# Scores of two attention heads issued together in the two row halves of TensorE's array

## The diff under test

A new helper score_pair issues the scores of heads h and h+1 together: it claims two banks, then issues the 128-column product of both heads, then the 256-column product of both. It is used for dsa and for both halves of moba, at the even heads only; at an odd head TensorE's list has no scores any more. fox keeps score_T. The rotation has three banks: 4, 5 and 1 in the dsa part (i = 10 to 17), 4, 5 and 1 in moba up to i = 7, and 4, 5 and 7 from i = 8 to i = 17. From i = 18 it is 4 and 5 again. The lists of VectorE, ScalarE and GpSimd keep their instructions and order; only bank numbers change in them.

```diff
--- before.py
+++ after.py
@@ -730,6 +730,17 @@
                     mm(b[:, P:384], qf(h)[:, P:S], kf(h)[:, 0:S], True, True).then_inc(of(full, "s", G[name][h]), 1)
                 return f
 
+            def score_pair(name, qf, kf):
+
+                def f(h):
+                    hs = (h, h + 1)
+                    b2 = [take("s", G[name][g]) for g in hs]
+                    for b, g in zip(b2, hs):
+                        mm(b[:, 0:P], qf(g)[:, 0:P], kf(g)[:, 0:P], True, True)
+                    for b, g in zip(b2, hs):
+                        mm(b[:, P:384], qf(g)[:, P:S], kf(g)[:, 0:S], True, True).then_inc(of(full, "s", G[name][g]), 1)
+                return f
+
             def value_T(name, nh, dv, vals, bt, ptb):
 
                 def f(h):
@@ -869,7 +880,7 @@
                     emptied(q, n, i)
             half = [slice(64 * (h % 2), 64 * (h % 2) + 64) for h in range(8)]
             score = [score_T("fox", lambda h: fqT[0:66, h // 4, h % 4, :], lambda h: fkT[0:66, h, :]),
-                     score_T("dsa", lambda h: dqT[half[h], h // 2, :], lambda h: dkT[half[h], h // 2, :])]
+                     score_pair("dsa", lambda h: dqT[half[h], h // 2, :], lambda h: dkT[half[h], h // 2, :])]
             value = [value_pair("fox", (0, 1), lambda h, t: big1[:, t, 1024 + h * 64:1088 + h * 64], ptb1),
                      value_pair("dsa", (0, 1), lambda h, t: dv[:, t, h * 64:h * 64 + 64], ptb1)]
 
@@ -888,12 +899,15 @@
                 if i == 8:
                     rotation[:] = [4, 5]
                 if i == 10:
+                    rotation[:] = [4, 5, 1]
                     next(outp)
                     for n in ("dqT", "dkT"):
                         emptied(q, n, 0)
                         emptied(q, n, 1)
+                if i == 18:
+                    rotation[:] = [4, 5]
                 h = head_at.get(i)
-                if h is not None:
+                if h is not None and (h < 8 or h % 2 == 0):
                     score[h // 8](h % 8)
                 next(proj, None)
                 h = head_at.get(i - 2)
@@ -973,19 +987,23 @@
             proj = chain(odd(3, (2, 3)), odd(4, (6, 7)), odd(5, (2, 3)))
             next(proj)
             moba_in(0)
-            score = [score_T(f"moba{g}", lambda h, g=g: qT2[half[h], 4 * g + h // 2, :],
+            score = [score_pair(f"moba{g}", lambda h, g=g: qT2[half[h], 4 * g + h // 2, :],
                              lambda h, g=g: kT2[half[h], 4 * g + h // 2, :]) for g in range(2)]
             value = [value_pair(f"moba{g}", (6 * g, 6 * g + 1),
                                 lambda h, t, g=g: big2[:, t, 2048 + 512 * g + h * 64:2112 + 512 * g + h * 64], ptb2)
                      for g in range(2)]
-            rotation[:] = [4, 5]
+            rotation[:] = [4, 5, 1]
             outp = out_steps((1, "out"), c_outo, range(8), 8, tiles(mh2, range(8)), tiles(ml2, range(8)),
                              mixed("moba0", "moba1"), (2, 3, 0, 1), mixed_high(4))
             for i in range(21):
+                if i == 8:
+                    rotation[:] = [4, 5, 7]
+                if i == 18:
+                    rotation[:] = [4, 5]
                 if i == 10:
                     moba_in(1)
                 h = head_at.get(i)
-                if h is not None:
+                if h is not None and h % 2 == 0:
                     score[h // 8](h % 8)
                 next(proj, None)
                 h = head_at.get(i - 2)
```

## The program it belongs to

```
layer 0:  proj = rmsnorm(x) @ w_in_even
          fox  (8 heads): softmax(q k^T / 8 + decay, causal) @ v
          dsa  (8 heads): softmax(q k^T / 8, the 64 keys chosen by the index) @ v
          x += concat(fox, dsa) @ w_out_even;   x += conv_glu_ffn(rmsnorm(x))
layer 1:  proj = rmsnorm(x) @ w_in_odd
          moba (16 heads; with 256 tokens one block, so plain causal): softmax(q k^T / 8, causal) @ v
          x += moba @ w_out_odd;                x += conv_glu_ffn(rmsnorm(x))
then:     a block of 8 latent-attention heads and 4 mLSTM heads, a mixture of 32 experts,
          a gated embedding and the last rmsnorm
```

## Baseline

| | |
|---|---|
| device time, three runs | 1072.55, 1072.99, 1076.62 us |
| median | 1072.99 us |
| the profiled execution, first to last instruction (span) | 1068.8 us |
| own device time of the profiled execution | not given beside its span; the median less the span is 4.2 us |
| PE busy | 1021.6 us, 96% of the span |
| DVE busy, ACT busy | 630.5 us (59%), 534.3 us (50%) |
| mean granted TensorE clock | 0.990 |
| loop of layer 0, dsa part | about 106 to 131 us from the start of the span |
| loop of layer 1 | about 368 to 440 us |

### Its profile

The page is one execution under the profiler, slowest core; times in us unless marked ns, Lnnn a source line. Parts: engine busy times, 40 slices in busy tenths (PEclk is TensorE's granted clock), DMA queues, the critical chain, the costliest instruction groups (busy, mean ns, idle before and its releaser), DMA issues.

```text
span 1068.8 us, 15373 instructions
## 1 busy us (share of the span) xinstructions
PE 1021.6 (96%) x6023; PEld 785.0 (73%) x6023; DVE 630.5 (59%) x1242; ACT 534.3 (50%) x941; POOL 86.5 (8%) x98
## 2 busy tenths in 40 slices
PE   6999899999999999999999999997979999999977
PEld 5776599999888876799999888775755454545435
DVE  4777678888646566678888547668642121212156
ACT  6667665555536456565555437756522121212155
POOL 0100002112000211001211002100000000000000
PEclk9999999999999999999999999999989999999999
DMA  8824255654655433356565563154549999999931
GB/s 278 308 95 142 80 158 161 195 197 160 200 194 192 161 119 119 118 160 195 160 197 198 181 188 116 54 164 172 183 140 411 409 409 409 409 409 409 405 114 40
DMA packets 112672, 224.62 MB, mean 210 GB/s; under 512 B 10559, under 2 KB 65234, under 8 KB 112594
## 3 DMA queue, kind: packets, MB, share of 16 engines
q1 hardware_dynamic: 112434, 223.04, 59.2%
q10 hardware_dynamic: 160, 0.53, 0.1%
HBM read 222.50 MB, written 1.05 MB: 209 GB/s over the span
## 4 chain that ended last, share of the span: by engine, by line
PE 87%; DVE 7%; ACT 3%; issue 1%; SPq 1%; DMA 1%; DVEq 0%; ACTq 0%
PE ps L543 83%; PE ps L547 4%; DVE wl L1872 1%; DVE smb L1886 1%; SPq L2777 1%; DMA ring<-in_w_in_even_dram 1%; DVE xs L1872 1%; ACT hh L1336 0%; DVE smb L1872 0%; ACT wh L1339 0%; ACT xh L1339 0%; SPq L2774 0%; DVE pb L1877 0%; DVE hl L1882 0%; ACT xg L1336 0%
## 5 line engine op out<-in xcount | busy, mean ns | idle before, releaser
L1872 DVE TENSOR_TENSOR wl<-ring,wh 128x1024 fp32r<-128x1024 f32 (+3 forms) x212 | 278.6, 1323 | 131.9 <-ACT wh L1339 130.7
L1339 ACT ACTIVATE wh<-ring 128x1024 fp32r<-128x1024 f32 (+3 forms) x212 | 222.6, 1052 | 147.7 <-PE ps L543 143.3
L543 PE MATMUL ps<-hh,wh 128*128 128x256 f32 x768 | 219.2, 286 | 1.4 <-DVE sA L1872 1.0
L543 PE MATMUL ps<-hh,wl 128*128 128x256 f32 x768 | 217.2, 284 | 0.0
L543 PE MATMUL ps<-hl,wh 128*128 128x256 f32 x768 | 215.5, 284 | 0.0
L543 PEld LDWEIGHTS ps<-hh,wh 128*128 128x128 f32 x768 | 147.9, 193 | 3.2 <-issue 1.4
L543 PEld LDWEIGHTS ps<-hh,wl 128*128 128x128 f32 x768 | 147.9, 193 | 0.0
L543 PEld LDWEIGHTS ps<-hl,wh 128*128 128x128 f32 x768 | 146.9, 193 | 0.3
L543 PE MATMUL ps<-ring,xg 128*64 128x512 f32 x320 | 85.5, 595 | 0.0
L543 PE MATMUL ps<-wh,hh 128*128 128x512 f32 (+3 forms) x192 | 79.3, 413 | 3.6 <-DVE wl L1872 3.5
L2725 POOL TENSOR_TENSOR fs<-fs,rt 128x256 f32<-128x256 f32 x44 | 52.5, 1212 | 368.3 <-ACT fs L1336 368.3
(11 more groups left out here) (287 smaller groups left out, 1691.7 us busy)
## 6 DMA issues: line engine op xcount, KB each, us to landing
ring<-in_w_up_dram SPq DMA_DIRECT2D x88, 512.0 KB, 4.7
ring<-in_w_down_dram SPq DMA_DIRECT2D x22, 1024.0 KB, 5.0
ring<-in_w_gate_e_dram SPq DMA_DIRECT2D x40, 512.0 KB, 7.7
ring<-in_w_up_e_dram SPq DMA_DIRECT2D x40, 512.0 KB, 9.0
ringx<-in_w_down_e_dram SPq DMA_DIRECT2D x16, 1024.0 KB, 8.4
ring<-in_w_down_e_dram SPq DMA_DIRECT2D x16, 1024.0 KB, 9.8
ring<-in_w_in_odd_dram SPq DMA_DIRECT2D x12, 1024.0 KB, 5.1
ringx<-in_w_gate_e_dram SPq DMA_DIRECT2D x24, 512.0 KB, 9.8
```

The costliest lines, as they stand in the source:

```text
L543: return e.matmul(o, l, r, start=start, stop=stop)
L1339: return e.activation(o, i, ACT.Copy)
L1872: return e.tensor_tensor(o, a, b, op)
```

## On the chip

New time over old: 0.9902, so faster.

The changed kernel took 1062.14 us (median of 4 runs, 1059.17 to 1067.12) beside 1074.49 us for the kernel before. The ratio is 0.9902, with a 95% interval from 0.9876 to 0.9927. By these two ratios the change makes the kernel 0.8 to 1.0% faster.

The account below looks back on a forecast made before the run. The prediction took PE, busy 96% of the span, as the bound, except where it waits for the softmax. Terms -3.5 - 2.1 - 1.8 = -7.4 us gave 1072.99 - 7.4 = 1065.6 us, range 1062.8 to 1068.8 us.

Parts of the forecast that it names:

- Rivals 3 and 5: Pairs: heads do not overlap in the new order, about 1072 us, chance 0.04; matmuls in strict order, 1066.8 us, chance 0.02.
- Heads 0 to 7 of moba: Layer 1: four odd heads' scores removed, two at 0.93 and two at 0.83 us, no PE waits; -3.5 us.
- Heads 8 to 15 of moba: Layer 1: -0.9 us for head 9's score and -1.2 us from head 10's score on, in all -2.1 us.
- T: Layer 1: start of head 10's score; head 14's transposes were forecast 16.9 us later, against 18.12 us before.
- the two links: Softmax: score's start to its maxima 0.95 us; maxima of one head to transposes of the head before 1.81 us.
- half of DVE's wait of 1.67 us: Layer 1, before head 14's maxima: half this wait counted as won, making 8.16 us from head 13's maxima to head 14's transposes 7.3.
- Layer 0: The dsa part: nothing won up to 113 us, then DVE limits the gain; -1.8 us.
- rival 1: Both loops: PE's time alone counts, 9.5 us gained (2.6 in layer 0), 1063.5 us; chance 0.13.
- the 0.97 us that head 11's score was to free: Layer 0, dense part after 113 us: this score moves into an idle stretch, so heads 12 and 13's scores start at 115.28 us.
- rival 2: Softmax chain takes more back: layer 0 gives 0.5, moba heads 8 to 15 0.9; -4.9 us, 1068.1 us; chance 0.14.
- The wait that I declared harmless: Layer 0, bank 5 shared by transposes of heads 13 and 14: costs nothing unless ACT is over 1 us later.
- Rival 4: TensorE's clock falls at new idle stretches of about 1.5 us in both layers; loses 16 us, 1081.6 us; chance 0.04.

Follow-up runs that it names:

- b1_old_order: The changed kernel, but within a pair both products of the even head come before both of the odd head; one execution, 1060.41 us.
- b3_same_half: The changed kernel, but a pair's second member repeats the even head's scores in the same row half, odd heads' scores left out; one execution, 1065.39 us.
- a4_banks: The kernel before, scores one head at a time, with only the new rotation over three banks; one execution, 1069.78 us.
- c2_act_only: The changed kernel, with the probabilities of the even heads of dsa scaled on ACT instead of DVE; one execution, 1068.46 us.
- a2_layer0: The change in layer 0's dsa part alone, layer 1 as in the kernel before; ratio 0.9983 of before.
- b5_before_fill: The kernel before, with the output projection's products ahead of the transposes from i = 12 (layer 0) and 13 (layer 1); one execution, 1067.44 us.
- b2_two_banks: The changed kernel with pairs, but the rotation keeps its two banks (4 and 5) everywhere; one execution, 1069.48 us.
- second session: The changed kernel unaltered, timed again in 6 runs beside the kernel before; ratio 0.9916.
- a3_layer1: The change in layer 1 alone, layer 0's dsa part as in the kernel before; ratio 0.9944 of before.
- a1_repeat: The changed kernel once more, unaltered, beside the kernel before; ratio 0.9916 (6 runs).

## Looking back

### Why the prediction was right

**Overlap.** Each pair costs 0.93 us at full clock, as read from the one pair of before. b1_old_order and b3_same_half show the cause: the row halves, whatever the order. Rivals 3 and 5 are out.

**Heads 0 to 7 of moba.** Forecast -3.5, measured -3.83 us, in every profile with the pairs in two halves (within 0.03 us). The term that was too small is a score between big products: 0.93 us in the sum, 1.06 us when I set the same products of before and after beside each other, at heads 1 and 3 alike; behind values it is 0.85 us for 0.83 us. In the rows of before:

```profile
417.05 0.50 PE L543 MATMUL ps<-wh,hh 128*128 128x512 f32 x1
417.38 0.39 PE L543 MATMUL ps<-wl,hh 128*128 128x512 f32 x1
417.61 0.39 PE L543 MATMUL ps<-wh,hl 128*128 128x512 f32 x1
```

The step behind the first big product is 0.33 us, not 0.23 us: 0.10 us more are paid after the row at which I had stopped counting. Twice 1.06 and twice 0.85 us make 3.8 us. These 0.10 us are not the row halves' own: behind transposes, which fill the array, the step is 0.32 us as well:

```profile
378.69 0.48 PE L543 MATMUL ps<-wh,hh 128*128 128x512 f32 x1
379.01 0.39 PE L543 MATMUL ps<-wl,hh 128*128 128x512 f32 x1
```

**Heads 8 to 15 of moba.** Forecast -2.1, measured -2.52 us. From T on, 18.12 us became 428.74 - 412.03 = 16.71 us, where the sum had 16.9 (its own terms, T + 9.5 and 7.3 us, give 16.8); head 9's score gave 1.08 us where the sum had 0.9, the same step missed. The sum also counts the wait of 422.24 us before as one for the softmax; it was for bank 4, and the third bank alone is worth 0.50 us here (a4_banks). The transposes of head 9 came at T + 2.76 us (414.79), to the hundredth what the two links gave. The next pair came at T + 4.63, forecast T + 4.7. The weak part is the end, where I gave back half of DVE's wait of 1.67 us. The rows of DVE after:

```profile
418.86 0.17 DVE L1916 RECIPROCAL rsi<-rs 128x2 f32<-128x2 f32 x1 [0.27 <-ACT pb L1354]
...
421.25 0.28 DVE L1904 CUSTOM_DVE_ANT_0 smb<-ps,cst 128x128 f32<-128x128 f32 x1
...
423.56 0.29 DVE L1904 CUSTOM_DVE_ANT_0 smb<-ps,cst 128x128 f32<-128x128 f32 x1 [1.28 <-PE ps L543]
```

The maxima of head 13 came at T + 9.22 (forecast 9.5), and from there to the transposes of head 14 it took 7.49 us (forecast 7.3). But the wait before the maxima of head 14 did not lose its reason: it is still 1.28 us long and still for the score. It gave back 0.39 us, not 0.84 us. That the end came out within 0.2 us is luck in part; where the rest of it was won is not shown.

**Layer 0.** Forecast -1.8, measured -1.63 us between two profiles with a fall, but 0.93 us without one. PE waits 0.56 and 1.49 us for DVE, at 118.29 and 125.72 us, where the sum had 0.6 us at 118.04 and a wait ending at 125.6. By PE's time alone it would have been 2.6 us, so rival 1 fails in this stage. The step that does not hold is the first one: the 0.97 us that head 11's score was to free in the dense part behind. That stretch looked dense because the clock was at 0.50 there; without a fall PE waits 0.86 us at the transposes of head 9 and head 12's score comes no earlier than in the old code. The later steps of the sum (0.8 us) hold: 0.94 us in both cases. I had taken the fall for a property of this place, so the agreement of 1.63 with 1.8 us is luck of the execution profiled, and 0.93 us is nearer to rival 2's 0.5 us for this stage. The wait that I declared harmless, bank 5 for heads 13 and 14, is harmless in the changed kernel and decides once ACT is later (c2_act_only).

**The clock.** Rival 4 did not come. Neither the 1.36 us in layer 1 nor the 1.49 us in layer 0 was followed by a fall in either profile of the changed kernel. Falls elsewhere are in the kernel before as well; the one in layer 1 (a2_layer0) came in the old code, and the one in the tail, which the profile of before does not have, came in b5_before_fill as well, which has no new pairs (1.09 us). The idea is not refuted for longer waits: a4_banks, with a wait of 2.40 us at 110.73 us, and b2_two_banks, with 1.93 and 2.14 us at 109.43 and 112.50 us, have the long falls (0.66 from 110 to 120 us). Whether the waits brought them is not shown.

**The sum.** -7.4 us of span was forecast; the loops gave -8.0 us between the first two profiles and 0.93 + 3.83 + 2.52 = 7.3 us without falls. That 7.3 is so near to 7.4 is two errors that cancel: layer 0 is 0.87 us too large in the sum, and layer 1 0.75 us too small. The predicted time, 1065.6 us, is 3.5 us above the median. Of these, 1.4 us are the span (1061.4 forecast, 1060.0 measured: 0.6 us in the loops, 0.8 us in the experts' stage, which scatters with the clock). The other 2.1 us lie around it: I added 4.2 us, the median of before less the span of a quicker execution, where the median of after is 2.1 us above its profiled span and that execution itself took 1061.78 us, 1.8 us above it. Between the medians the gain is 12.4 us (1074.49 to 1062.14) and in the second session 10.0 us (1072.63 to 1062.68), more than forecast and more than the loops show. In runs of the second session with the same mean clock, 0.992, it is 9.3 us: 1069.26 to 1070.13 us before (four runs) and 1059.89 and 1060.55 us after (two runs). A mean does not say where the falls lie, so the 1 to 2 us beyond the loops are not placed.

### What to carry to other kernels

Two products of 64 rows in different row halves and different banks cost as much as one (0.93 and 0.92 us here); the rest of the gain is the extra time ahead of and behind a score, which must be counted up to the second product behind it. Pairing moves work forward and opens waits for the softmax behind it: give the pair a third bank, and put independent products between the pair and the transposes (1.6 and 1.1 us more in the two stages here). A stretch that looks dense at a clock of 0.50 may hide a wait: look at the granted clock before counting what a removed product frees. When moving work to another engine to shorten a chain, look for the copies on that engine that a shared bank waits for.

### What the runs showed of the hardware

- **The granted clock falls in one execution and not in another, at the same code.** From 110.3 to 113.0 us it was 0.50 in the profile of before and 1.00 in a3_layer1, with the same instructions; the stage took 34.77 and 33.49 us. The tail stage of a1_repeat was 3.46 us longer than after's; busy times in that stage, of after and of a1_repeat:

```profile
1027.00:1057.00 30.00, 23.97 (x112) 19.65 (x112) 20.23 (x37) 19.91 (x31) 0.00 (x0) 0.99 0.05 19
```

```profile
1024.00:1036.00 12.00, 10.12 (x34) 8.46 (x35) 7.60 (x13) 8.41 (x14) 0.00 (x0) 0.57 0.01 3
```

  Set beside each other record by record, PE of a1_repeat is 1.83 us ahead of after's at 1026.98 us of after and 1.49 us behind it at 1032.90 us, all of it lost where its clock is down. The stages that differ in this way differ by up to 2.8 us in the third block's attention, about 1 us in the experts' stage and 3.5 us in the tail. The timed runs of one kernel spread with their mean granted clock: in the second session the kernel before took 1069.26 to 1070.13 us in the four runs at 0.992 and 1074.64 to 1075.43 us in the three at 0.984; the changed kernel 1059.89 and 1060.55 us at 0.992 and 1067.53 us at 0.984. Where the clock is steady, a stage's length from one profile tells 0.1 us apart; medians of a few timed runs do not.
- **A matmul in the other row half overtakes.** In b1_old_order the odd head's four records, all behind the even head's in the list, start between them and add 0.01 us (0.93 against 0.92 us). In one row half the second product adds 0.64 us (1.57 against 0.93 us).
- **A score between big products is paid on the way in and again behind it**: 0.32 us instead of 0.23 us into the row-half product, and 0.33 us instead of 0.23 us at the second product behind it. Only the first is the row halves' own: into a full-array transpose the step is 0.24 us (378.21 to 378.45 us of before), while behind it the second product also takes 0.32 us.
